# Retention decay tables moved from the second prompts' projections to the other half's keys and values

## What was changed

The eight `tables` stages leave the list at `hproj("c1")`, where they stood among the first 28 of its 32 stages, and are spread over the seven stages made of `kvo`, `so` and two modulation columns (`ada`). The new order there is: kvo 0, table, kvo 1, table, kvo 2, table, ada 12, table, kvo 3, table, so, table, ada 13, table, table. No instruction is added or dropped.

```diff
@@ -189,11 +189,11 @@
         return out
     o += forward(0)
     o += spread([("kd", 1, "s", b) for b in range(4)] + hproj("c0"), [("ada", i) for i in range(8, 12)]) + [("inv1", tc) for tc in range(4)]
-    o += spread(hproj("c1"), [("tables", h4, m) for h4 in range(4) for m in range(2)], upto=28) + forward(1)
+    o += hproj("c1") + forward(1)
     ctx = []
     for s in range(4):
         ctx += [("cfwd", 0, s), ("cprod", 0, s)]
-    o += ctx[:4] + [("inv2", cc, part) for part in range(2) for cc in range(4)] + spread([("kvo", c) for c in range(4)] + [("so",)], [("ada", 12), ("ada", 13)])
+    o += ctx[:4] + [("inv2", cc, part) for part in range(2) for cc in range(4)] + spread(spread([("kvo", c) for c in range(4)] + [("so",)], [("ada", 12), ("ada", 13)]), [("tables", h4, m) for h4 in range(4) for m in range(2)])
     ctx = ctx[4:]
     for n in range(7):
         if n < 4:
```

## What the kernel has to compute

```python
log_g = jnp.log(gamma)
pos = jnp.arange(RET_CHUNK, dtype=jnp.float32)
rel = pos[:, None] - pos[None, :]
lower = rel >= 0
dmat = jnp.where(lower[None], jnp.exp(jnp.where(lower, rel, 0.0)[None] * log_g[:, None, None]), 0.0)
q_decay = jnp.exp((pos + 1.0)[None] * log_g[:, None])
def step(s, qkv):
    qc, kc, vc = qkv
    att = jnp.einsum('bhid,bhjd->bhij', qc, kc) * dmat
    o = (jnp.einsum('bhij,bhjv->bhiv', att, vc)
         + jnp.einsum('bhid,bhdv->bhiv', qc, s) * q_decay[None, :, :, None])
...
h = rmsnorm(x, norm1) * (1 + scale1) + shift1
proj = h @ w_in
u = short_conv3(hu, conv_w, conv_b, grid_w).astype(f32)
hv, hx1, hx2 = jnp.split(u, 3, axis=-1)
z = hx1 * long_conv(hv, kers[0], hb[0])
z = hx2 * long_conv(z, kers[1], hb[1])
```

## The kernel as it stood

| What | Value |
|---|---|
| Time, median of 3 runs | 1002.03 us (1000.43 to 1003.36) |
| Time of the profiled execution | 1000.54 us |
| Span of its slowest core | 999.0 us (all cores 993.5 to 999.0) |
| TensorE matmuls busy | 923.1 us, 92% |
| VectorE busy | 530.3 us, 53% |
| ScalarE busy | 395.9 us, 40% |
| GpSimd busy | 85.5 us, 9% |
| Chain that ended last | TensorE 77%, VectorE 11%, ScalarE 5% |

### Profiler output for the unedited kernel

The page is one execution under the profiler, slowest core; times in us unless marked ns, Lnnn a source line. Parts: engine busy times, 40 slices in busy tenths (PEclk is TensorE's granted clock), DMA queues, the critical chain, the costliest instruction groups (busy, mean ns, idle before and its releaser), DMA issues.

```text
span 999.0 us, 15583 instructions; the slowest of 8 cores (993.5 to 999.0 us)
## 1 busy us (share of the span) xinstructions
PE 923.1 (92%) x5074; PEld 449.0 (45%) x5074; DVE 530.3 (53%) x1105; ACT 395.9 (40%) x696; POOL 85.5 (9%) x107
## 2 busy tenths in 40 slices
PE   4659998999789789999997999999999999999996
PEld 1224454354334336554553444444444444444485
DVE  5882756888786686445684655532122222222234
ACT  3774667441660343554537444332113111131112
POOL 5723100000010101000000200200000000000000
PEclk9868999999999989999999999999999999999999
DMA  9991671290097634972230897699410002100023
GB/s 168 228 156 57 143 181 41 53 193 1 2 126 106 84 45 70 143 101 69 75 128 11 155 206 146 139 171 167 72 53 11 32 27 69 43 11 33 32 69 111
DMA packets 76071, 93.10 MB, mean 93 GB/s; under 512 B 3192, under 2 KB 54072, under 8 KB 75738
## 3 DMA queue, kind: packets, MB, share of 16 engines
q0 software_dynamic: 47952, 45.88, 32.8%
q1 hardware_dynamic: 28042, 46.23, 15.1%
HBM read 123.29 MB, written 14.68 MB: 138 GB/s over the span
## 4 chain that ended last, share of the span: by engine, by line
PE 77%; DVE 11%; ACT 5%; issue 4%; DMA 2%; DVEq 0%; ACTq 0%; SPq 0%; POOLq 0%
PE ps L851 23%; PE ps L862 8%; PE ps L805 7%; PE ps L543 6%; PE ps L686 5%; PE ps L871 4%; PE ps L832 4%; PE ps L679 3%; PE ps L821 3%; PE ps L519 2%; DMA arena<-w_ada 1%; PE ps L618 1%; DVE arena L1360 1%; DVE arena L1235 1%; DVE arena L1390 1%
## 5 line engine op out<-in xcount | busy, mean ns | idle before, releaser
L851 PE MATMUL ps<-arena 128*128 128x512 bf16 x1056 | 228.9, 379 | 0.0
L851 PEld LDWEIGHTS ps<-arena 128*128 128x128 bf16 x1056 | 103.3, 98 | 125.6 <-issue 1.7
L1625 DVE TENSOR_TENSOR arena<-ps,arena 128x512 bf16<-128x512 f32 x66 | 45.7, 692 | 165.0 <-PE ps L851 165.0
L1153 ACT ACTIVATE arena<-ps 128x512 f32<-128x512 f32 x66 | 39.3, 595 | 145.9 <-PE ps L851 145.5
L543 PE MATMUL ps<-arena 128*128 128x512 bf16 x352 | 86.1, 393 | 8.0 <-ACT arena L988 7.8
L805 PE MATMUL ps<-arena 128*128 128x512 bf16 x384 | 89.2, 383 | 0.0
L862 PE MATMUL ps<-arena 128*128 128x512 bf16 x352 | 76.3, 379 | 0.0
L1142 ACT ACTIVATE arena<-arena 128x512 f32<-128x512 f32 x40 | 25.2, 630 | 110.5 <-DVE arena L1601 96.3
L686 PE MATMUL ps<-arena 128*128 128x512 bf16 x288 | 68.8, 389 | 0.0
L1601 DVE SCALAR_TENSOR_TENSOR arena<-ps,sm,arena 128x512 f32<-128x512 f32 x40 | 30.0, 749 | 69.3 <-PE ps L862 57.6
L805 PEld LDWEIGHTS ps<-arena 128*128 128x128 bf16 x384 | 37.6, 99 | 44.5 <-issue 2.8
(11 more groups left out here) (229 smaller groups left out, 1317.6 us busy)
## 6 DMA issues: line engine op xcount, KB each, us to landing
arena<-w_f POOLq DMA_DIRECT2D x10, 1024.0 KB, 34.7
arena<-xT SPq DMA_DIRECT2D x4, 2048.0 KB, 20.9
arena<-w_ada POOLq DMA_DIRECT2D x16, 512.0 KB, 9.4
arena<-w_in POOLq DMA_DIRECT2D x8, 1024.0 KB, 18.0
arena<-xT SPq DMA_DIRECT2D x24, 256.0 KB, 9.3
x1s<-arena SPq DMA_DIRECT2D x24, 256.0 KB, 7.4
arena<-w_ada POOLq DMA_DIRECT2D x4, 1024.0 KB, 38.6
arena<-fts SPq DMA_DIRECT2D x8, 512.0 KB, 4.9
```

The source lines that it names most:

```text
L851: ins = pe.matmul(ps, lhsT=w[cb][:, k, c:c + 128], rhs=HT[t][:, k, :], start=k == 0, stop=k == 7)
L1153: act.activation(out=SA[ch % 2], in_=B["fa", t, ch], func=AF.Silu).then_inc(A.sem, 1); A("fa", t, ch)
L1625: v.tensor_tensor(out=UT[:, ch, :], in0=B["fb", t, ch], in1=SA[ch % 2], op=ALU.mult).then_inc(V.sem, 1); V("ut", t, ch)
```

## Timing with the edit

Faster: a run takes 0.67% less time than it did.

| | Before | Changed |
|---|---|---|
| Median | 1002.03 us (1000.43 to 1003.60, 5 runs) | 994.62 us (994.27 to 998.05, 5 runs) |
| Ratio, 95% interval | | 0.9933 (0.9916 to 0.9951) |
| Profiled execution, span of its slowest core | 1000.54 us, 999.0 us | 998.05 us, 996.5 us |
| TensorE matmuls busy | 92% | 94% |
| Chain that ended last | TensorE 77%, VectorE 11%, ScalarE 5% | TensorE 85%, VectorE 6%, ScalarE 4% |

The kernel became 7.4 us faster by the medians; the ratio's interval allows 5 to 8 us. The slowest core of the profiled execution after is another one, and the cores reach these stages up to 6 us apart. First the page's own lines, of the changed kernel's slowest core: busy time, then the shares of the chain that ended last.

The account below looks back on a forecast made before the run. The prediction took a loop between VectorE and ScalarE, not TensorE, to bound the kernel around the change. From 1002.0 us it subtracted 13 and added 7 given back, for 996 us, range 990.5 to 1000.5.

Parts of the forecast that it names:

- 13 us won up to the other half's keys and values: Second prompts' projections: without the tables, the start of the keys and values moves forward by 13 us.
- 7 us given back behind them: Tables around the state's chain: one ahead and three behind delay ScalarE's query and transform copies, giving back 7 us.
- VectorE's chain gets 16.3 us shorter, and TensorE can't follow quite so far: Second prompts' projections: VectorE loses 9.4 us waiting and 6.9 us masking; TensorE's idle time and lowered clock are 10.3 us.
- a few us more: Forward transforms behind the second prompts' projections: further waiting to be won beyond TensorE's 10.3 us.
- One table fits between two pairs of projections: Keys and values: one table, about 1.7 us as a loop, fits into the 3.5 us of each pair.
- One table just ahead of the state's chain costs about 2.6 us, three behind it about 4.5: Around the state: ScalarE's copies queue behind these tables and the chain behind has no slack, 7 us together.
- The gain should reach the end: Rest of the kernel: all that follows is dense TensorE work, so the net gain should stay.
- The way to slower: Keys and values: tables stretch each pair, TensorE's clock falls, 15 us or more given back, 1006 us; chance slower 0.06.

## Review

### Why the prediction was right

The forecast was 996 us, between 990.5 and 1000.5, made of 13 us won up to the other half's keys and values and 7 us given back behind them; measured were 994.6 us, with 13.8 and 6.8 in the traces. The times below are counted from the last matmul of the sample's first inverse transform, a point ahead of the change, and are means over the cores.

- **Main cause.** The second prompts' projections were held up by a loop between VectorE and ScalarE. Each table's masking stood on VectorE directly behind its exponentials on ScalarE and ahead of the next short convolution, so VectorE waited 9.4 us in all, and the next convolution's first step on ScalarE waited for VectorE, 13.6 us in all. Taking the tables out moved the end of the convolutions 15.0 us forward (42.4 to 27.4 us). This was shown in the old place too: with the same 24 masking steps left there but put one convolution later, VectorE's wait fell to 1.1 us, the convolutions ended 9.5 us earlier and the kernel took 991.9 us. So nearly two thirds of the 15 us came from the order alone; the remaining 5.5 us are what the tables still cost there, and which part of it is VectorE's masking (6.9 us busy) and which ScalarE's exponentials was not separated.
- **VectorE's chain gets 16.3 us shorter, and TensorE can't follow quite so far.** This held. VectorE's chain lost 15.0 us, the start of the keys and values moved 13.8 us (forecast 13). With the tables gone the chain of waits there is TensorE but for short pieces, and TensorE is busy 39.2 of 40 us at clock 1.00. The 13 itself was 10.3 us of idle time and lowered clock, read from the trace, and "a few us more" that no row gave, so its closeness is in part luck.
- **One table fits between two pairs of projections.** This held for TensorE's projections, and even for two: the 48 matmuls of the first three pairs took 10.5 us with no table, with one and with two behind each pair. It did not hold at no cost. With one table, the state's first matmul came 16.2 us after the first keys instead of 15.1, as VectorE's last decayed keys stood behind a table: 1.1 us that the forecast put at nothing. With two, that matmul waited 5.7 us for VectorE's keys.
- **One table just ahead of the state's chain costs about 2.6 us, three behind it about 4.5.** The sum held, the first term by luck. From the keys and values to the state's copy it takes 21.5 us instead of 19.0, which is 2.5 us more; but 1.1 of them are those just named, and the state's own steps took 5.3 us instead of 3.9, so that 1.4 us is left for the table ahead of it. From the state's copy to the first prompt product 4.3 us more are lost, because ScalarE's copies stand behind the three tables. That this is the way it costs was shown with all eight tables behind the state: TensorE waited 14.0 us at once, the kernel gave back 14.3 us and took 1001.6 us. A wrong idea of mine, ahead of the runs that followed, was that pulling the three forward would save 4 us: with none behind the state the product came only 0.4 us earlier, the time being lost ahead of the state instead.
- **The gain should reach the end.** This held: 7.0 us at the first prompt product, 6.8 at the own half's first gate matmul, 7.4 in the medians.
- **The way to slower**, tables that stretch each pair of projections and a falling clock, with 15 us or more given back, did not come about with this placement. The clock did fall behind the state (0.76 between 324 and 338 us on core 5), but what is given back up to the product is 6.8 us; the order with all eight tables behind the state came near 15, with 14.3 us.

### What to carry to other kernels

When two in-order engines pass small pieces back and forth, look at which instruction stands behind the wait, not only at the busy time: here a filler with 6.9 us of VectorE's work cost 15 us of the main chain, and moving its second half one stage behind its first recovered 9.5 of them without moving it elsewhere. That kernel took 991.9 us where moving all of it away gave 994.6, and it was 2.5 us ahead at the first prompt product too, so try the order within a stretch before a move to another. A filler moved to an idle stretch (a loop of 1.8 us a table here) was nearly free only where it was shorter than the gap that it stood in, and where nothing behind it on either engine's queue was awaited. Take a ledger between fixed points of the traces before believing a net figure: 7 us here was 13.8 minus 6.8, and the 2.5 us that matched a forecast term of 2.6 were two costs of 1.1 and 1.4.

### What the runs showed of the hardware

Times counted from a common point agree between cores far better than the spans do: over the eight cores of the changed kernel the end of the short convolutions comes at 27.3 or 27.4 us behind the last matmul of the first inverse transform, while the spans run from 987.9 to 996.5 us.

A wait on TensorE can cost more than its length. In the changed kernel the four transform matmuls behind its 3.4 us wait and the 16 projection matmuls (L686) behind those met a granted clock of 0.50, the 1.2 GHz level, until about 332 us. The 16 took 4.85 us, where the same 16 took 3.61 us at clock 1.00 in the kernel before. (The four took 1.94 us against 1.60, but at either clock they came 0.49 us apart, at the pace of ScalarE's copies.) Up to the first prompt product this loss cost nothing, as that chain is VectorE's: from its first step to its last (329.26 to 340.97 us) it took 11.71 us, as in the kernel before (336.73 to 348.44).

The state's 16 matmuls took 1.05 us at clock 1.00 after a wait of 0.8 us in the kernel before, 1.05 us after 1.9 us in the changed kernel, and 1.87 us at clock 0.50 after 5.7 us with all tables ahead of the state. The length of the last wait alone doesn't tell: after the 3.2 us wait at 341.53 us the first two matmuls took 0.59 us at clock 1.00, and the next one, 1.4 us on, met 0.50.
